# Gathering a mixture of experts' two tables in turn, set by set, in place of groups of eight

## The chip, the core and the metric

The kernel is one program on one NeuronCore of a Trainium2 chip. Its time is the device time of that core in microseconds (us), and lower is better. TensorE is called PE below, VectorE DVE, ScalarE ACT, GpSimd POOL and SyncE SP, as in the profile.

## What is computed

Two transformer blocks over 256 tokens with a width of 1024. The first ends in a layer of product-key experts (PEER), and that layer is what the change touches:

```python
def chunk(xc):                                     # 128 tokens
    q = (xc @ w_query).reshape(PEER_CHUNK, PEER_HEADS, 2, PEER_SUBKEY_DIM)
    s = jnp.einsum('chpd,hpnd->chpn', q, sub_keys).astype(jnp.float32)
    s1, i1 = lax.top_k(s[:, :, 0], PEER_TOPK)
    s2, i2 = lax.top_k(s[:, :, 1], PEER_TOPK)
    cand = (s1[..., :, None] + s2[..., None, :]).reshape(...)
    best, flat = lax.top_k(cand, PEER_TOPK)
    experts = i1[flat // PEER_TOPK] * PEER_N_KEYS + i2[flat % PEER_TOPK]
    g = jax.nn.softmax(best, axis=-1)
    act = jax.nn.gelu(jnp.einsum('cd,chkd->chk', xc, u[experts]), approximate=False)
    return jnp.einsum('chk,chkd->cd', g * act, v[experts])
```

There are 8 heads with 16 experts each, so each token has 128 slots, and each slot needs one row of 1024 floats of the table U and one of the table V. The routing (two top-16 searches over 128 keys, a third over the sums, and the search for the experts' numbers) decides which rows. Ahead of this layer stand two attentions, behind it a block with a feed-forward layer, a mixer, and another feed-forward layer.

## The kernel before

**Tiling.** Tokens lie on the 128 partitions, in two tiles (`tt` 0 and 1). A *set* is the rows that one slot of one tile needs of one table: 128 rows of 4 KB, 0.52 MB, one indirect DMA. There are 2 tiles x 128 slots x 2 tables = 512 sets. A *group* is eight slots (`GB = 8`), so there are 32 groups, and the loops of the engines run over them.

**Buffers.** Eight buffers of one set each hold the rows. Set number `n` of the list `SETS` goes to buffer `n % 8` (`rows_of`; the first 256 sets lie in `ring`, the later ones in `arena`). Before POOL issues set `n`, it waits until set `n - 8` is used (`used(pool, n - GB)`). Whoever reads a set last counts `rows_used[n % 8]` up.

**What is done with a set.** A U set is multiplied by the normalized tokens and summed, one dot product per token (`dot_rows`, on DVE, line 2026). When a group has its eight, ACT applies Gelu (`gelu_group`), DVE multiplies by the softmax weights (`gate_group`, line 2033), and ACT builds six diagonal matrices of the gates (`diag_group`). A V set is scaled by its gate and added up: slots 0, 1, 2 and 4, 5, 6 of a group by PE, as a product of the diagonal matrix and the rows (`sum_group`, line 1383), slots 3 and 7 by DVE (`add_row`, line 2043), as `on_pe` says. A U set of group `g` goes with V sets of group `g - 1`, whose gates are ready by then.

**Order before.** All is written by hand. POOL gathers eight U sets of a group, then the eight V sets of the group before (line 745). DVE does in each turn of its loop: two dot products, the gate of the group before, six dot products, then whatever routing is due, then the two additions. The routing of the later heads is spread over turns by the tables `KEYS_AT` (`top_keys`: turns 3, 4, 9, 10, 14, 16) and `ROUTE_AT` (`top_pairs`: turns 1, 5, 11, 18; `pick` and `normalize` one turn later), and turn 1 also holds the second tile's norm (`normed(1)`). In groups 2 to 10 PE computes the second tile's queries and key scores behind its sums. Each engine works its queue in order.

Of the kernel before, what the change touches and what calls it, by code (L numbers as in the profile page):

```python
# [25 lines left out]
QT = 2  # L26
# [71 lines left out]
def program(nc, t, out):  # L98

    ctx = ExitStack()  # L100
    with ctx:
# [107 lines left out]
        GB = 8  # L209
# [7 lines left out]
        SETS = [("u", 0)]  # L217
        for g in range(1, QT * GROUPS):
            SETS += [("u", g), ("v", g - 1)]
        SETS += [("v", QT * GROUPS - 1)]  # L220
        first_set = {group: GB * i for i, group in enumerate(SETS)}

        def set_of(kind, tt, slot):

            return first_set[kind, tt * GROUPS + slot // GB] + slot % GB
# [321 lines left out]
        def _(sp):  # L547
# [63 lines left out]
            def ffn_loads(f):  # L611
# [11 lines left out]
                def first(b, parity, c):  # L623
                    n = 3 * b + c
                    if f == 0 and n == 0:
                        for last in range(QT * SLOTS - GB, QT * SLOTS):
                            used(sp, last)
                    elif f == 0 and n == 2:
                        landed_set(sp, len(SETS) * GB - 2)
                    elif f == 0:  # L630
                        return
                    else:
                        mix_slot_used(len(MIX) - RING + n)
# [41 lines left out]
        def _(pool):  # L675
# [56 lines left out]
            for kind, group in SETS:  # L732
                tt, first = group // GROUPS, group % GROUPS * GB
                if (kind, group) == ("v", GROUPS):
                    final_scale(0)
                for i, (piece_tile, head, _) in enumerate(PIECES):
                    if kind == "u" and (tt, first) == (piece_tile, head * TOPK):
                        pool.wait_ge(routed.sem, i + 1)
                for slot in range(first, first + GB):
                    n = set_of(kind, tt, slot)  # L740
                    if n >= GB:
                        used(pool, n - GB)
                    elif n == 6:
                        pool.wait_ge(d_full.sem, d_at["wo", 1, 1] + 1)
                    gp.indirect_dma_start(out=rows_of(n), out_offset=None, in_=t["peer_" + kind][0],  # L745
                                          in_offset=bass.IndirectOffsetOnAxis(ap=expert[tt][:, slot:slot + 1], axis=0)).then_inc(rows_ld[n % GB], 16)

            for n in range(len(SETS) * GB - GB, len(SETS) * GB):
                used(pool, n)
# [10 lines left out]
        def _(sc_e):  # L760
# [196 lines left out]
            for group in range(QT * GROUPS):  # L957
                gelu_group(group)
                if group == NORM1_AT:
                    root(("h1", 1))  # L960
                if group == QUERY1_AT:
                    for b in range(2):
                        evac(("hnT", 1, b), lambda bank: [(hnT[:, 4 * b:4 * b + 4, P:2 * P], bank[:, :].rearrange("p (k n) -> p k n", k=4))])
# [661 lines left out]
        def _(ve):  # L1625
# [435 lines left out]
            for group in range(QT * GROUPS + 1):  # L2061
                tt, first = group // GROUPS, group % GROUPS * GB
                if group < QT * GROUPS:
                    if first == 0:
                        ve.wait_ge(hn_in_psum.sem, tt + 1)
                    dot_rows(tt, range(first, first + 2))
                if group:
                    gate_group(group - 1)
                if group < QT * GROUPS:
                    dot_rows(tt, range(first + 2, first + GB))  # L2070
# [7 lines left out]
                if group == NORM1_AT:  # L2078
                    normed(1)
                if group:  # L2080
                    tb, fb = divmod(group - 1, GROUPS)
                    for slot in range(fb * GB, fb * GB + GB):
                        if not on_pe(tb, slot):
                            add_row(tb, slot)
                    if fb == GROUPS - 1:
# [232 lines left out]
```

## Time and profile before

| | |
|---|---|
| time, median of 3 runs | 1595.07 us (1591.04 to 1599.96) |
| span of the profiled execution, first to last instruction | 1554.8 us |
| PE busy | 1233.7 us (79%) |
| DVE busy | 1047.1 us (67%) |
| POOL busy | 572.7 us (37%) |
| ACT busy | 426.1 us (27%) |
| moved by the software DMA queue (POOL's) | 306.26 MB |
| share of the chain that ended last | PE 59%, DMA 14%, POOL 11%, DVE 8% |

For the profiled execution the page gives the span; the median lies 40.3 us above it, and that difference is what lies around the span. A busy time is a sum over the whole program. The stage of the change is found by its line numbers: the gathers are line 745 of POOL, and they run from 217 to 946 us.

### The profile page before, as it was taken

How to read it: one execution, taken by the hardware profiler on the slowest of the kernel's cores; microseconds unless marked ns; L12 is line 12 of the kernel's file. 1: busy time of each engine (PE TensorE's matmuls, PEld its weight loads, DVE VectorE, ACT ScalarE, POOL GpSimd, SP SyncE). 2: the span in 40 equal slices, each digit the busy share in tenths (PEclk: the TensorE clock that was granted, in tenths of full speed). 3: DMA queues.
4: the chain of work that ended last, by engine and by line, in shares of the span. 5: the costliest groups of instructions: out<-in, count | busy, mean ns of one | idle time of the engine just before them, and what ended most of it. 6: DMA issues, size and time to landing. Idle time of an engine off the chain costs nothing.

```text
span 1554.8 us, 17801 instructions
## 1 busy us (share of the span) xinstructions
PE 1233.7 (79%) x6525; PEld 893.8 (57%) x6525; DVE 1047.1 (67%) x1923; ACT 426.1 (27%) x738; POOL 572.7 (37%) x626
## 2 busy tenths in 40 slices
PE   6988896667876564575556558999999999999997
PEld 4555574234443221232222225989989999899996
DVE  5767467878588666775665564677776777656556
ACT  1145313021102100200210113333335555344332
POOL 4100016667776666767777774010010000000000
PEclk9996898779888776877787779999999999899999
DMA  9834148999999999999999999678848556355561
GB/s 329 341 121 152 34 178 309 376 363 368 389 396 377 346 379 394 379 362 388 382 368 360 390 358 344 208 269 303 288 150 297 176 168 206 128 162 190 197 207 69
DMA packets 179710, 435.47 MB, mean 280 GB/s; under 512 B 13881, under 2 KB 84610, under 8 KB 179638
## 3 DMA queue, kind: packets, MB, share of 16 engines
q0 software_dynamic: 84384, 306.26, 51.9%
q1 hardware_dynamic: 94214, 126.18, 24.3%
q10 hardware_dynamic: 1040, 2.10, 0.4%
q8 instruction: 41, 0.67, 0.2%
q14 instruction: 31, 0.25, 0.0%
HBM read 433.44 MB, written 2.14 MB: 280 GB/s over the span
## 4 chain that ended last, share of the span: by engine, by line
PE 59%; DMA 14%; POOL 11%; DVE 8%; issue 6%; ACT 2%; SPq 0%; DVEq 0%; POOLq 0%
PE quad L1429 14%; PE quad_a L1383 8%; PE quad L1383 7%; PE quad_a L1534 7%; DMA arena<-in_peer_v_dram,arena 6%; POOL arena L745 6%; PE quad_a L1443 6%; DMA ring<-in_peer_v_dram,arena 5%; POOL ring L745 5%; PE quad_a L1139 3%; PE quad_a L1235 2%; PE quad L1217 2%; PE quad_a L1611 2%; DMA ring<-in_ffn_w_gu_dram 2%; PE quad_a L1599 1%
## 5 line engine op out<-in xcount | busy, mean ns | idle before, releaser
L1383 PE MATMUL quad_a<-arena 128*128 128x512 f32 x384 | 202.2, 691 | 147.6 <-DMA arena<-in_peer_v_dram,arena 147.6
L1383 PE MATMUL quad<-ring,arena 128*128 128x512 f32 x360 | 191.1, 695 | 111.5 <-DMA ring<-in_peer_v_dram,arena 108.1
L1383 PEld LDWEIGHTS quad_a<-arena 128*128 128x128 f32 x384 | 84.6, 225 | 264.6 <-issue 264.3
L745 POOL DMA_INDIRECT ring<-in_peer_u_dram,arena x136 | 137.8, 1013 | 206.2 <-DVE arena L2006 130.8
L1383 PEld LDWEIGHTS quad<-ring,arena 128*128 128x128 f32 x360 | 79.6, 226 | 216.0 <-issue 216.0
L1429 PE MATMUL quad<-u_hi,w_hi 128*128 128x256 f32 x704 | 199.1, 283 | 2.0 <-DVE u_lo L1926 2.0
L1429 PE MATMUL quad<-u_lo,w_hi 128*128 128x256 f32 x704 | 199.1, 283 | 0.0
L1429 PE MATMUL quad<-u_hi,w_lo 128*128 128x256 f32 x704 | 198.9, 283 | 0.0
L1884 DVE TENSOR_TENSOR w_lo<-ring,w_hi 128x2048 fp32r<-128x2048 f32 x66 | 150.7, 2289 | 52.0 <-ACT w_hi L929 51.7
L697 POOL DMA_DIRECT2D arena<-in_w_ada_dram x60 | 31.8, 531 | 400.2 <-DVE arena L1677 395.3
L2026 DVE CUSTOM_DVE_ANT_0 arena<-ring,quad 128x1024 f32<-128x1024 f32 x128 | 154.7, 1220 | 35.3 <-DMA ring<-in_peer_u_dram,arena 19.1
L2026 DVE CUSTOM_DVE_ANT_0 arena<-arena,quad_a 128x1024 f32<-128x1024 f32 x120 | 144.8, 1220 | 23.7 <-DMA arena<-in_peer_u_dram,arena 18.1
L923 ACT ACTIVATE arena<-ident,arena 128x128 f32<-128x128 f32 x192 | 59.6, 389 | 355.7 <-DVE arena L2033 355.7
L745 POOL DMA_INDIRECT arena<-in_peer_u_dram,arena x120 | 130.9, 1091 | 58.7 <-PE quad_a L1383 32.3
L745 POOL DMA_INDIRECT arena<-in_peer_v_dram,arena x136 | 129.7, 954 | 43.1 <-issue 39.4
L929 ACT ACTIVATE w_hi<-ring 128x2048 fp32r<-128x2048 f32 x66 | 126.0, 1914 | 68.6 <-DMA ring<-in_ffn_w_gu_dram 68.6
L1429 PEld LDWEIGHTS quad<-u_hi,w_hi 128*128 128x128 f32 x704 | 134.6, 191 | 4.0 <-issue 1.9
L1429 PEld LDWEIGHTS quad<-u_lo,w_hi 128*128 128x128 f32 x704 | 134.4, 191 | 1.5
L1429 PEld LDWEIGHTS quad<-u_hi,w_lo 128*128 128x128 f32 x704 | 134.4, 191 | 0.0
L745 POOL DMA_INDIRECT ring<-in_peer_v_dram,arena x120 | 113.1, 943 | 40.9 <-issue 36.0
L2043 DVE SCALAR_TENSOR_TENSOR hx<-arena,hx 128x1024 f32<-128x1024 f32 x34 | 43.8, 1289 | 116.8 <-DMA arena<-in_peer_v_dram,arena 116.6
L1534 PE MATMUL quad_a<-u_hi,w_lo 128*128 128x256 f32 x288 | 81.2, 282 | 0.0
(364 smaller groups left out, 2257.2 us busy)
## 6 DMA issues: line engine op xcount, KB each, us to landing
ring<-in_ffn_w_gu_dram SPq DMA_DIRECT2D x44, 1024.0 KB, 9.3
arena<-in_w_ada_dram POOLq DMA_DIRECT2D x60, 512.0 KB, 6.4
ring<-in_ffn_w_down_dram SPq DMA_DIRECT2D x22, 1024.0 KB, 5.0
ring<-in_w_mix_in_dram SPq DMA_DIRECT2D x20, 1024.0 KB, 6.3
arena<-in_peer_w_query_dram SPq DMA_DIRECT2D x4, 2048.0 KB, 7.9
ring<-in_w_ada_dram POOLq DMA_DIRECT2D x12, 512.0 KB, 10.5
arena<-in_w_in_dram SPq DMA_DIRECT2D x3, 2048.0 KB, 35.2
arena<-in_w_out_dram SPq DMA_DIRECT2D x2, 2048.0 KB, 10.8
```

The lines of the kernel that those rows point to most:

```text
L697: gp.dma_start(buffer, src).then_inc(ld_ada[i], 16)
L745: gp.indirect_dma_start(out=rows_of(n), out_offset=None, in_=t["peer_" + kind][0], in_offset=bass.IndirectOffsetOnAxis(ap=expert[tt][:, sl ...
L923: diag_ready.mark(ac.activation(diag[:, i % DIAGS], ident, ACT.Copy, scale=gate[tt][:, slot:slot + 1]))
L929: ac.activation(w_hi[slot], w_slots[slot], ACT.Copy).then_inc(hi_ready.sem, 1)
L1139: last = te.matmul(bank[0:ROWS[tt], 0:width], nT[:, k, COL0[tt]:COL0[tt] + ROWS[tt]], rhs[:, k], start=(k == 0), stop=(k == KD - 1))
L1383: last = te.matmul(sum_side[tt][:, cols], diag[:, i % DIAGS], rows_of(n)[:, cols], start=(slot == pe_slots[0]), stop=(slot == pe_slots[-1] ...
L1429: last = te.matmul(psum[c][:, w * SEQ:(w + 1) * SEQ], weight[a][:, k, (c % 2) * P:(c % 2 + 1) * P], (u_hi, u_lo)[b][:, k], start=(k == 0 a ...
L1443: last = te.matmul(psum[4 + 2 * tt + n][:, :], (h_hi, h_lo)[a][:, c, tt * P:(tt + 1) * P], weight[b][:, c % 2, n * 512:(n + 1) * 512], sta ...
L1534: last = te.matmul(bank[:, a * SEQ:(a + 1) * SEQ], w[i][:, k, cols], u[j][:, k], start=start, stop=stop)
L1884: v.tensor_tensor(w_lo[slot], w_slots[slot], w_hi[slot].bitcast(F32), ALU.subtract).then_inc(lo_ready.sem, 1)
L2026: v.tensor_tensor_reduce(out=prod[:, slot % 2], in0=rows_of(n), in1=hn_side[tt], scale=1.0, scalar=0.0, op0=ALU.mult, op1=ALU.add, accum_o ...
L2043: v.scalar_tensor_tensor(out=hx[:, tt], in0=rows_of(n), scalar=gate[tt][:, slot:slot + 1], in1=hx[:, tt], op0=ALU.mult, op1=ALU.add).then_ ...
```

## The change

The list `SETS` no longer has groups of eight in it but single sets: eight U sets first, then one U set and one V set in turn, the V set being eight slots behind, and eight V sets last. With eight buffers, U sets then use the even buffers and V sets the odd ones, except at both ends. In a turn of DVE's loop the gate product comes first, then four dot products, the addition of slot 3, the routing that is due, four dot products, and the addition of slot 7. On ACT the root of the second tile's norm moves ahead of the Gelu of its group.

```diff
-        SETS = [("u", 0)]
-        for g in range(1, QT * GROUPS):
-            SETS += [("u", g), ("v", g - 1)]
-        SETS += [("v", QT * GROUPS - 1)]
+        SETS = [("u", 0, slot) for slot in range(GB)]
+        for at in range(GB, QT * SLOTS):
+            SETS += [("u", *divmod(at, SLOTS)), ("v", *divmod(at - GB, SLOTS))]
+        SETS += [("v", *divmod(at, SLOTS)) for at in range(QT * SLOTS - GB, QT * SLOTS)]
...
             for group in range(QT * GROUPS):
-                gelu_group(group)
                 if group == NORM1_AT:
                     root(("h1", 1))
+                gelu_group(group)
...
             for group in range(QT * GROUPS + 1):
                 tt, first = group // GROUPS, group % GROUPS * GB
+                if group:
+                    gate_group(group - 1)
+                    tb, fb = (group - 1) // GROUPS, (group - 1) % GROUPS * GB
                 if group < QT * GROUPS:
                     if first == 0:
                         ve.wait_ge(hn_in_psum.sem, tt + 1)
-                    dot_rows(tt, range(first, first + 2))
+                    dot_rows(tt, range(first, first + 4))
                 if group:
-                    gate_group(group - 1)
-                if group < QT * GROUPS:
-                    dot_rows(tt, range(first + 2, first + GB))
+                    add_row(tb, fb + 3)
                 if group in KEYS_AT:
                     top_keys(*KEYS_AT[group])
...
                 if group == NORM1_AT:
                     normed(1)
+                if group < QT * GROUPS:
+                    dot_rows(tt, range(first + 4, first + GB))
                 if group:
-                    tb, fb = divmod(group - 1, GROUPS)
-                    for slot in range(fb * GB, fb * GB + GB):
-                        if not on_pe(tb, slot):
-                            add_row(tb, slot)
-                    if fb == GROUPS - 1:
+                    add_row(tb, fb + 7)
+                    if fb == SLOTS - GB:
                         add_sum(tb)
```

POOL's loop is rewritten to walk the new list; its waits for the routing stay at the same U slots.

POOL's queue, early in the stage. `rows_used0` to `rows_used7` are the counts of the eight buffers; each gather waits for the buffer it fills. Before:

```order
L745 DMA ring<-in_peer_u_dram,arena 128x1024 [waits rows_used6]
L745 DMA ring<-in_peer_u_dram,arena 128x1024 [waits rows_used7]
L745 DMA ring<-in_peer_v_dram,arena 128x1024 [waits rows_used0]
L745 DMA ring<-in_peer_v_dram,arena 128x1024 [waits rows_used1]
L745 DMA ring<-in_peer_v_dram,arena 128x1024 [waits rows_used2]
L745 DMA ring<-in_peer_v_dram,arena 128x1024 [waits rows_used3]
```

The same six places now:

```order
L742 DMA ring<-in_peer_u_dram,arena 128x1024 [waits rows_used6]
L742 DMA ring<-in_peer_v_dram,arena 128x1024 [waits rows_used7]
L742 DMA ring<-in_peer_u_dram,arena 128x1024 [waits rows_used0]
L742 DMA ring<-in_peer_v_dram,arena 128x1024 [waits rows_used1]
L742 DMA ring<-in_peer_u_dram,arena 128x1024 [waits rows_used2]
L742 DMA ring<-in_peer_v_dram,arena 128x1024 [waits rows_used3]
```

A U set now fills a buffer that a U set left, and a V set one that a V set left.

DVE's queue at the `top_keys` of turn 3. `ISA` is a dot product with its read-out behind it, `MAX` to `MAX_INDEX` the search, `SCALAR_TENSOR_TENSOR hx` an addition. Before:

```order
L2026 ISA arena<-ring,quad 128x1024
L2026 ISA arena 128x1
L1931 MAX arena<-arena 128x8 x4
L1934 MAX_INDEX arena<-arena 128x8 x4
L1937 MATCH_REPLACE arena<-arena 128x128 x4
L1940 MAX arena<-arena 128x8 x4
L1943 MAX_INDEX arena<-arena 128x8 x4
L2043 SCALAR_TENSOR_TENSOR hx<-ring,arena,hx 128x1024 x2
```

Now:

```order
L2040 SCALAR_TENSOR_TENSOR hx<-ring,arena,hx 128x1024
L1928 MAX arena<-arena 128x8 x4
L1931 MAX_INDEX arena<-arena 128x8 x4
L1934 MATCH_REPLACE arena<-arena 128x128 x4
L1937 MAX arena<-arena 128x8 x4
L1940 MAX_INDEX arena<-arena 128x8 x4
L2023 ISA arena<-ring,quad 128x1024
L2023 ISA arena 128x1
```

The search stood between the turn's last dot product and its first addition, and now stands between its first addition and its fifth dot product.

DVE's queue where a turn begins (turn 3). `TENSOR_TENSOR arena 128x8` is the gate product. Before:

```order
L2043 SCALAR_TENSOR_TENSOR hx<-ring,arena,hx 128x1024 x2
L2026 ISA arena<-ring,quad 128x1024
L2026 ISA arena 128x1
L2026 ISA arena<-ring,quad 128x1024
L2026 ISA arena 128x1
L2033 TENSOR_TENSOR arena<-arena 128x8
```

Now:

```order
L2023 ISA arena<-ring,quad 128x1024
L2023 ISA arena 128x1
L2040 SCALAR_TENSOR_TENSOR hx<-ring,arena,hx 128x1024
L2030 TENSOR_TENSOR arena<-arena 128x8
L2023 ISA arena<-ring,quad 128x1024
```

Ahead of the gate product stood two dot products of the new group, and now stands the addition of the old group's slot 7.

## Rows read from the trace of the kernel before

**Rows 1.** DMA queues between 240 and 940 us: packets, MB, share of sixteen engines
```profile
q0 software_dynamic: 71035, 258.66, 97.1%
```

**Rows 2.** Timeline of POOL: start, us, operation, [idle, releaser]; both ends
```profile
217.16 1.03 POOL L745 DMA_INDIRECT ring<-in_peer_u_dram,arena  x1 [130.81 <-DVE arena L2006]
...
946.34 0.94 POOL L745 DMA_INDIRECT arena<-in_peer_v_dram,arena  x1 [0.30 <-issue]
```

**Rows 3.** Timeline of POOL at 480 us: no wait, two releases by PE
```profile
479.14 0.94 POOL L745 DMA_INDIRECT ring<-in_peer_v_dram,arena  x1 [0.30 <-issue]
...
483.48 0.94 POOL L745 DMA_INDIRECT ring<-in_peer_u_dram,arena  x1 [1.71 <-PE quad L1383]
485.20 0.94 POOL L745 DMA_INDIRECT ring<-in_peer_u_dram,arena  x1 [0.78 <-PE quad L1383]
```

**Rows 4.** Waits of POOL, 240 to 950 us: total, times, longest
```profile
POOL ring L745 <- PE quad L1383: 34.4, 42, 2.0
POOL arena L745 <- PE quad_a L1383: 34.0, 44, 3.4
POOL ring L745 <- DVE hx L2043: 6.9, 3, 2.5
...
POOL arena L745 <- DVE hx L2043: 1.5, 1, 1.5
```

**Rows 5.** Windows: stretch, length, busy us by engine (times), PEclk, DMA share, GB/s
```profile
487.00:495.00 8.00, 3.97 (x16) 2.10 (x14) 5.92 (x10) 4.50 (x9) 6.17 (x7) 1.00 0.90 298
...
470.00:480.00 10.00, 4.22 (x14) 2.34 (x13) 9.36 (x37) 3.69 (x6) 7.56 (x9) 0.77 1.02 409
```

**Rows 6.** Timeline of PE, and two windows (columns of rows 5)
```profile
470.76 0.28 PE L1235 MATMUL quad_a<-arena 128*128 128x128 f32 x1
476.82 13.26 PE L1383 MATMUL quad<-ring,arena 128*128 128x512 f32 x24 [5.78 <-DMA ring<-in_peer_v_dram,arena]
...
484.00:488.00 4.00, 4.00 (x11) 1.80 (x10) 1.44 (x2) 0.00 (x0) 2.67 (x3) 1.00 0.95 331
...
476.00:482.00 6.00, 5.18 (x6) 2.16 (x7) 5.69 (x42) 3.53 (x5) 4.10 (x5) 0.50 1.03 415
```

**Rows 7.** All gathers (line 745): from issue to landing
```profile
DMA to landing us min/median/max: 4.1/6.2/10.7
```

**Rows 8.** Dot product; DVE timeline: blocks and the addition behind each
```profile
L2026 DVE CUSTOM_DVE_ANT_0 arena<-ring,quad 128x1024 f32<-128x1024 f32 x128 | 154.7, 1220 | 35.3 <-DMA ring<-in_peer_u_dram,arena 19.1 <-ACT quad L905 7.5 <-issue 3.7
...
255.50 0.19 DVE L1959 CAST arena<-arena 128x64 f32<-128x64 uint32 x1
...
261.94 2.67 DVE L2043 SCALAR_TENSOR_TENSOR hx<-ring,arena,hx 128x1024 f32<-128x1024 f32 x2
...
276.50 0.18 DVE L1987 CAST ring<-arena 128x32 bf16<-128x32 uint32 x1
...
283.75 1.28 DVE L2043 SCALAR_TENSOR_TENSOR hx<-ring,arena,hx 128x1024 f32<-128x1024 f32 x1
...
499.47 0.19 DVE L1987 CAST ring<-arena 128x64 bf16<-128x64 uint32 x1
...
508.52 2.67 DVE L2043 SCALAR_TENSOR_TENSOR hx<-ring,arena,hx 128x1024 f32<-128x1024 f32 x2
...
546.30 0.87 DVE L1931 MAX8 arena<-arena 128x8 f32<-128x128 f32 x4
...
551.64 1.28 DVE L2043 SCALAR_TENSOR_TENSOR hx<-ring,arena,hx 128x1024 f32<-128x1024 f32 x1
```

**Rows 9.** DVE and POOL at 415 us: an addition, an issue beside it
```profile
415.20 1.28 DVE L2043 SCALAR_TENSOR_TENSOR hx<-ring,arena,hx 128x1024 f32<-128x1024 f32 x1 [3.93 <-DMA ring<-in_peer_v_dram,arena]
...
415.52 1.78 POOL L745 DMA_INDIRECT ring<-in_peer_u_dram,arena  x1 [0.30 <-PE quad L1383]
```

**Rows 10.** DVE and POOL in the first group: gate, waiting gather
```profile
248.44 0.17 DVE L2033 TENSOR_TENSOR arena<-arena 128x8 f32<-128x8 f32 x1 [5.02 <-ACT arena L912]
...
250.14 0.94 POOL L745 DMA_INDIRECT ring<-in_peer_v_dram,arena  x1 [4.62 <-DVE arena L2026]
```

More of the change, by code:

```diff
@@ L215, in program @@
         diag = area(arena, 31776, DIAGS * P).rearrange("p (b n) -> p b n", b=DIAGS)
-        SETS = [("u", 0)]
-        for g in range(1, QT * GROUPS):
-            SETS += [("u", g), ("v", g - 1)]
-        SETS += [("v", QT * GROUPS - 1)]
-        first_set = {group: GB * i for i, group in enumerate(SETS)}
+        SETS = [("u", 0, slot) for slot in range(GB)]
+        for at in range(GB, QT * SLOTS):
+            SETS += [("u", *divmod(at, SLOTS)), ("v", *divmod(at - GB, SLOTS))]
+        SETS += [("v", *divmod(at, SLOTS)) for at in range(QT * SLOTS - GB, QT * SLOTS)]
+        set_at = {name: n for n, name in enumerate(SETS)}
         def set_of(kind, tt, slot):
-            return first_set[kind, tt * GROUPS + slot // GB] + slot % GB
+            return set_at[kind, tt, slot]
         def rows_of(n):
@@ L628, in first @@
                     elif f == 0 and n == 2:
-                        landed_set(sp, len(SETS) * GB - 2)
+                        landed_set(sp, len(SETS) - 2)
                     elif f == 0:
@@ L731, in _ @@
             pool.wait_ge(a_full.sem, a_at["ps", 0, 1] + 1)
-            for kind, group in SETS:
-                tt, first = group // GROUPS, group % GROUPS * GB
-                if (kind, group) == ("v", GROUPS):
+            for n, (kind, tt, slot) in enumerate(SETS):
+                if (kind, tt, slot) == ("v", 1, 0):
                     final_scale(0)
                 for i, (piece_tile, head, _) in enumerate(PIECES):
-                    if kind == "u" and (tt, first) == (piece_tile, head * TOPK):
+                    if (kind, tt, slot) == ("u", piece_tile, head * TOPK):
                         pool.wait_ge(routed.sem, i + 1)
[L739 to L748, printed above, removed]
+                if n >= GB:
+                    used(pool, n - GB)
+                elif n == 6:
+                    pool.wait_ge(d_full.sem, d_at["wo", 1, 1] + 1)
+                gp.indirect_dma_start(out=rows_of(n), out_offset=None, in_=t["peer_" + kind][0],
+                                      in_offset=bass.IndirectOffsetOnAxis(ap=expert[tt][:, slot:slot + 1], axis=0)).then_inc(rows_ld[n % GB], 16)
+            for n in range(len(SETS) - GB, len(SETS)):
                 used(pool, n)
```

## The prediction

> **What bounds the kernel now.** I read the page first: no engine is busy throughout, PE at most, 79% of the span (the table above). The table of slices then shows one stretch of some 730 us in which the DMA engines are busy nine tenths and more, while PE, DVE and POOL are not. This is the expert stage: the software DMA queue alone takes 97.1% of the sixteen engines between 240 and 940 us [rows 1]. The change touches nothing else, so the whole question is how long that stage lasts.
>
> The stage is a chain on POOL: it issues 512 gathers of 0.52 MB in a fixed order, the first at 217.16 us and the last at 946.34 us [rows 2], 729.2 us for 511 steps. A step without a wait is 0.94 us of issuing and 0.30 us between, 1.24 us [rows 3]; 511 of these are 635 us. So 94 us are something else, and the POOL rows tell what: waits for PE (34.4 + 34.0 us over 86 rows, of which 0.30 each is the ordinary gap, and 1.2 us in three more: 43.8 us net), waits for DVE's row additions (6.9 + 1.5 us over 4, 7.2 net) [rows 4], 11.5 us of waits for dot products nearly all in the first two groups, and 29.5 us by which 48 issues last longer than 0.94 us (the sum over the 512 issue rows; one is in [rows 9]).
>
> The DMA engines could go faster than they do: with a full queue they move 409 GB/s, that is 1.28 us per set, but 298 GB/s for 8 us after POOL has stalled [rows 5]. POOL's 1.24 us and the queue's 1.28 us are nearly equal, so what POOL loses is hardly made up: a stall of POOL is a loss of the stage.
>
> Why it waits for PE: at 476.82 us PE has been idle for 5.78 us when the first V row lands, and its clock is at 1.2 GHz (0.50) until 482 us; only then 2.4 GHz (1.00) [rows 6]. At the high clock a row takes 1.72 us, the distance of the issues at 483.48 and 485.20 us, both released by PE [rows 3]; at the low one twice that, 3.4 us. Meanwhile V rows land every 1.28 us, and the U gathers that need their buffers wait: 0.46, 1.41 and 0.48 us net in this group. The pattern is in nearly all 31 groups, 1.4 us in the mean.
>
> **The change, part by part.** (1) Order of gathers. Every set still waits for the set eight before it. In the old order a U set waits for a V set and the reverse; now U waits for the U four slots before it, V for such a V. V rows then land every 2.6 us, against 1.72 us of PE, in place of every 1.28 us. The 43.8 us of waits for PE should mostly go. What stays: 3.1 us in the group in which two weight loads of 1 MB each join the queue, and what PE still lags. PE now has a pause of about 3.4 us at each slot that DVE takes and so may fall to 1.2 GHz at times, and in groups 2 to 10 it has query columns between two groups. Bounds: 0 if it stays warm, 31 us (1 us a group) if every third row or so is cold; I take 5 us, as three rows at 3.4 us just fit a cycle. Gain: 43.8 - 3.1 - 5 = 35.7 us.
>
> (2) Place of the routing. This is the part against the change. From issue to landing a gather takes 6.2 us in the middle [rows 7]. When a V set of slot 3 lands, at t = 0, its issue began at -6.2 us, and the gather nine places later, U of slot 0 of the next group, is due 9 x 1.24 us after that: at +5.0 us, or +5.6 us with one prolonged issue between. It needs the buffer of slot 4 of this group. DVE adds the row of slot 3 (1.28 us), then runs the routing block B, and only then does the dot product of slot 4 (1.22 us [rows 8]) and some 0.3 us of signals: +2.8 us + B. So POOL stalls B - 2.8 us. Before, the block stood between slot 7's dot product and slot 3's addition; the V set of slot 3 lands four sets after that dot product, so 4 us more were free, and only the long blocks made POOL wait, by the 7.2 us above.
>
> The blocks, from their first row to the addition behind them [rows 8]: top_keys 5.34 us, six times; top_pairs with four heads 5.4 us (its rows look the same in time), three times; pick and normalize with four heads 9.02 us, three times; the first group's top_pairs and normed 6.44 us; the second's pick 7.25 us. Stalls: 9 x 2.6 + 3 x 6.2 + 3.6 + 4.5 = 50 us. Bounds: if the queue is shallow and landing takes 4.1 us, its least [rows 7], the due time is 2.1 us later and 14 blocks cost 21 us; if each block costs its full length, 89 us, for which landing would have to take some 9 us throughout (the longest is 10.7). I take 50, from the middle landing time. Less the old 7.2 us: a net loss of 43 us.
>
> (3) Gate products first. The gate needs ScalarE's Gelu of the group before. The addition of slot 7 now lies between, 1.28 us where two dot products lay; the V row that waits for the gate lands three sets (3.9 us) after the last dot product, so this costs nothing in a steady group. In the first it does: the gate comes at 248.44 us, held by ScalarE's other work, and two dot products that ran before it now follow; POOL already waited until 250.14 us [rows 10]. Now the ninth gather onward waits for those dot products, and the V sets among them for a cold PE. That is 5 us more (bounds 1 and 8).
>
> (4) POOL's prolonged issues. At 415.20 us an addition begins, reads two SBUF operands and ends at 416.48 us; an issue of POOL that began 0.32 us into it ends 0.82 us behind it, 1.78 us in place of 0.94 [rows 9]. 48 issues are so prolonged, 0.61 us each. With POOL seldom stalled, about 60 of the 64 additions should meet an issue: 36 us, 7 us more (bounds 0 and 10). The Trainium skill's page "SBUF — State Buffer", section "SBUF: two separate sides", says that descriptors for a DMA issued from GpSimd cannot be written while DVE holds the port pair that the two share; its example is a copy in a 2-port mode, the trace shows the delay beside a two-operand fp32 addition. By that page the transfer engines starve rather than compete, and the sum would treat it as here; no other time comes out.
>
> ScalarE gets one more table load in the first group, inside a wait. All that follows 946 us moves as a whole.
>
> **Sum.** -35.7 + 43 + 5 + 7 = +19 us. On the profiled span: 1554.8 + 19 = 1574 us. The median of 1595.07 us lies 40.3 us above that span; I carry this over: 1614 us, 1.2% slower.
>
> **The rivals.** (a) *The blocks hide after all.* The queue is drained slightly each group, since POOL is slower than 1.28 us with its prolonged issues; then landing takes near 4.1 us and each block is 2.1 us cheaper. For it speaks the small difference of 1.24 and 1.28 us; against it, the middle of 6.2 us over 512 gathers, stalls included. Price: 19 - 29 = -10 us, 1585 us. This one ends on the other side; it decides from a landing time below 5.5 us. (b) *Halfway*: blocks at 36 us and the start without loss, 1597 us. (c) *A cold PE becomes the pace.* With rows at 2.6 us and pauses near 3.4 us it sits at 1.2 GHz: six rows of 3.4 us are 20.4 us of a group of 21, and the query groups stall POOL. For it: the clock fell within 5 us of the last matmul [rows 6]; against it: PE is never idle that long while it lags. Price 26 us more: 1640 us. The skill's page "TensorE: Matmul & The Clock Gate", section "HAM oscillation", describes such a loop, short matmul bursts between DMA waits that each start slow; that is this rival, and the trace shows it for the old order, in which each V run starts at 1.2 GHz. (d) That the order is not what the words say is excluded by the listings above.
>
> **How the numbers follow.** Forecast (1603 to 1628 us) 0.46; (a) 0.2; (b) 0.18; (c) 0.16. Range 1584 to 1642 us, to hold 8 in 10: it takes in (a) and (c) at their prices. A measurement of this kernel can tell about 0.5%, 8 us. Faster by more: 0.22, most of (a) and a little of (b). Within: 0.18. Slower: 0.60.
>
> **What would show it.** The first and last gather should lie 748 us apart in place of 729. POOL's waits for PE should fall from 70 us gross to under 25; its waits for DVE's dot products should rise from 13 to 60 us and more, with single waits of 2.5 us behind top_keys and 6 us behind pick. Groups without routing should take some 21.3 us, those before took 22.5. DMA rates should dip behind the blocks and nowhere else. I am wrong if waits behind top_keys are under 1 us, if PE's clock stays at 0.50 through groups, or if the plain groups are not shorter.

## The result and the profile after

| | time, us | against before |
|---|---|---|
| before | 1598.9 median (1591.0 to 1601.5, 7 runs) | |
| changed | 1607.5 median (1603.9 to 1609.6, 7 runs) | 1.0059 (1.0039 to 1.008) |

The change costs 0.6%, 8.6 us. The forecast was 1614 us, which is 19 us or 1.2% more than before. The sign is right and the time lies 6.5 us off, but the effect is about half of the one forecast, and its terms did not come out as they were priced. The first thing to see is a line of the page that was not in question: the span. The changed kernel's page says

```profile
span 1605.8 us, 17805 instructions
```

which is 1.7 us under its median time. A second profile of the kernel before, unchanged, says

```profile
span 1597.2 us, 17801 instructions
```

again 1.7 us under the median. So the 40.3 us that I took for work around the span are not there. The first profiled execution of before was 42 us quicker than the second, and none of the 52 timed executions of that kernel took less than 1583 us. So all terms that I measured for the prediction were measured in an unusual execution. The second profile is the right thing to compare with.

The ends of the gather stage, second profile of before, POOL's timeline (columns as in [rows 2]):

```profile
218.04 1.03 POOL L745 DMA_INDIRECT ring<-in_peer_u_dram,arena  x1 [132.58 <-DVE arena L2006]
...
987.22 0.94 POOL L745 DMA_INDIRECT arena<-in_peer_v_dram,arena  x1 [0.30 <-issue]
```

and of the changed kernel:

```profile
215.81 1.03 POOL L742 DMA_INDIRECT ring<-in_peer_u_dram,arena  x1 [130.61 <-DVE arena L2003]
...
998.42 1.74 POOL L742 DMA_INDIRECT arena<-in_peer_v_dram,arena  x1 [0.30 <-issue]
```

The stage takes 769.2 us and 782.6 us: +13.4. The 8.6 us of the spans are this, less 2.2 us before the stage and 2.6 us behind it. Where POOL's time goes, the 0.30 us of an ordinary gap taken off each wait, by what the waiting gather's buffer was last read by:

| us | before, first profile | before, second profile | changed |
|---|---|---|---|
| first to last gather | 729.2 | 769.2 | 782.6 |
| waits for dot products | 11.5 | 18.5 | 69.9 |
| waits for DVE's additions | 7.5 | 26.3 | 0 |
| waits for PE | 43.8 | 54.7 | 47.9 |
| prolonged issues | 29.5 (48) | 33.1 (47) | 27.0 (48) |

The same in the profile's own waits, POOL of the changed kernel from 240 to 1000 us, to hold against [rows 4]:

```profile
POOL ring L742 <- DVE arena L2023: 52.6, 10, 12.9
POOL arena L742 <- remote: 20.3, 8, 3.8
POOL arena L742 <- DVE arena L2023: 11.5, 2, 6.0
POOL arena L742 <- PE quad_a L1380: 9.2, 6, 2.4
POOL ring L742 <- remote: 8.9, 4, 2.8
POOL ring L742 <- PE quad L1380: 6.1, 2, 5.8
```

"DVE arena L2023" are the dot products: few waits, and long. "remote" is a release for which the profile has no instruction that ended just then. The software queue's share, [rows 1], falls to 91.0% between 240 and 980 us (92.8% in the second profile of before):

```profile
q0 software_dynamic: 69720, 253.88, 91.0%
```

**The blocks.** POOL's timeline at four of them, the gather of slot 0 each time:

```profile
318.19 0.94 POOL L742 DMA_INDIRECT ring<-in_peer_u_dram,arena  x1 [5.51 <-DVE arena L2023]
...
398.13 0.94 POOL L742 DMA_INDIRECT ring<-in_peer_u_dram,arena  x1 [6.99 <-DVE arena L2023]
...
470.11 0.94 POOL L742 DMA_INDIRECT ring<-in_peer_u_dram,arena  x1 [2.20 <-DVE arena L2023]
...
544.61 0.94 POOL L742 DMA_INDIRECT ring<-in_peer_u_dram,arena  x1 [6.01 <-DVE arena L2023]
```

They stand behind top_keys of turn 3, pick of turn 6, top_keys of turn 9, pick of turn 12. The windows below show the dip of the transfers behind the first of them (316 to 322 us), and a full queue in a plain stretch (840 to 850 us):

```profile
316.00:322.00 6.00, 5.41 (x37) 4.26 (x36) 5.96 (x11) 0.21 (x1) 2.90 (x4) 1.00 0.53 189
...
840.00:850.00 10.00, 6.85 (x13) 2.69 (x12) 6.05 (x9) 0.00 (x0) 7.81 (x8) 0.83 1.02 404
```

Why do 318.19 and 470.11 differ, with the same work ahead of them? DVE's timeline in the turn of the first:

```profile
309.29 0.86 DVE L1928 MAX8 arena<-arena 128x8 f32<-128x128 f32 x4
...
312.54 0.87 DVE L1937 MAX8 arena<-arena 128x8 f32<-128x128 f32 x4
315.01 0.09 DVE L1940 MATCH_VALUE_LOAD arena<-arena 128x8 f32 x1 [1.59 <-remote]
...
316.19 1.22 DVE L2023 CUSTOM_DVE_ANT_0 arena<-ring,quad 128x1024 f32<-128x1024 f32 x1
```

Here DVE idles 1.59 us inside the search, although it waits only for its own step before, done at 313.41 us. This block takes 6.9 us, that at 463.27 us 5.3. In the second profile of before nine blocks hold 40 us of such idle time (the block of turn 4 is 10.5 us long, and two of its rows stand below), in the changed kernel five hold 11 us, in the first profile of before none:

```profile
339.69 0.87 DVE L1940 MAX8 arena<-arena 128x8 f32<-128x128 f32 x4 [3.27 <-remote]
...
342.55 0.09 DVE L1943 MATCH_VALUE_LOAD arena<-arena 128x8 f32 x1 [1.99 <-remote]
```

The longer blocks are why waits for additions are 26.3 us in the second profile and 7.5 in the first. PE's counts (the signals by which an instruction tells the others that it is done) are late in the same way. In the changed kernel:

```profile
743.38 7.08 PE L1380 MATMUL quad_a<-arena 128*128 128x512 f32 x12 [3.16 <-DMA arena<-in_peer_v_dram,arena]
...
748.24 0.95 POOL L742 DMA_INDIRECT arena<-in_peer_v_dram,arena  x1 [1.67 <-PE quad_a L1380]
749.50 0.94 POOL L742 DMA_INDIRECT arena<-in_peer_u_dram,arena  x1 [0.30 <-issue]
...
753.26 0.95 POOL L742 DMA_INDIRECT arena<-in_peer_v_dram,arena  x1 [2.82 <-remote]
```

The row for which the gather of 753.26 us waits ended with 748.75 us, inside the 7.08 us; its count came at 753.0. Worked out from the trace's records of the counts, of which some are missing, each matched to a row of PE and to the gather that waits for it: over 1 us late are 0 of 186 in the first profile of before, 14 of 109 in the second and 20 of 111 in the changed kernel, by 4.5 us at most.

### The profile page after: what moved, and what is told of

Read it like the earlier page. It is cut to its first block, busy times and chain, and to the rows that moved or that the text cites. A ratio compares the mean times of both kernels' runs of the same rounds, so it can differ in the third digit from the quotient of the medians.

```text
span 1605.8 us, 17805 instructions
## 1 busy us (share of the span) xinstructions
PE 1285.4 (80%) x6525; PEld 892.9 (56%) x6525; DVE 1048.0 (65%) x1923; ACT 426.5 (27%) x739; POOL 573.0 (36%) x626
## 4 chain that ended last, share of the span: by engine, by line
PE 44%; POOL 22%; issue 11%; DVE 10%; DMA 8%; ACT 2%; another core or an unknown queue 2%; SPq 0%; DVEq 0%; POOLq 0%
PE quad L1426 13%; POOL arena L742 13%; POOL ring L742 9%; PE quad_a L1531 6%; PE quad_a L1440 6%; PE quad_a L1136 3%; DMA arena<-in_peer_v_dram,arena 2%; PE quad_a L1232 2%; DMA ring<-in_peer_v_dram,arena 2%; PE quad L1214 2%; DMA ring<-in_ffn_w_gu_dram 2%; DMA ring<-in_peer_u_dram,arena 2%; PE quad_a L1608 2%; PE quad_a L1596 1%
## 5 line engine op out<-in xcount | busy, mean ns | idle before, releaser
L1380 PE MATMUL quad_a<-arena 128*128 128x512 f32 x384 | 227.0, 741 | 126.7 <-DMA arena<-in_peer_v_dram,arena 85.0
L1380 PE MATMUL quad<-ring,arena 128*128 128x512 f32 x372 | 218.1, 732 | 123.6 <-DMA ring<-in_peer_v_dram,arena 100.2
L2023 DVE CUSTOM_DVE_ANT_0 arena<-arena,quad_a 128x1024 f32<-128x1024 f32 x124 | 150.6, 1221 | 134.3 <-DMA arena<-in_peer_u_dram,arena 122.3
L2023 DVE CUSTOM_DVE_ANT_0 arena<-ring,quad 128x1024 f32<-128x1024 f32 x128 | 153.1, 1219 | 109.3 <-DMA ring<-in_peer_u_dram,arena 84.6
L742 POOL DMA_INDIRECT ring<-in_peer_u_dram,arena x132 | 131.6, 997 | 228.1 <-DVE arena L2003 130.6
L1881 DVE TENSOR_TENSOR w_lo<-ring,w_hi 128x2048 fp32r<-128x2048 f32 x66 | 150.7, 2290 | 51.7 <-ACT w_hi L926 51.3
L909 ACT ACTIVATE arena<-arena 128x8 f32<-128x8 f32 x32 | 6.7, 210 | 584.5 <-DVE arena L2023 322.4
L742 POOL DMA_INDIRECT ring<-in_peer_v_dram,arena x124 | 123.3, 995 | 53.5 <-issue 38.4
L742 POOL DMA_INDIRECT arena<-in_peer_u_dram,arena x124 | 124.0, 1000 | 50.0 <-issue 38.5
L1674 DVE SCALAR_TENSOR_TENSOR arena<-arena,c_act 128x1024 f32<-128x1024 f32 x56 | 70.8, 1279 | 3.9 <-DMA arena<-in_w_ada_dram 3.8
```

What stands on the lines that cost most here:

```text
L1380: last = te.matmul(sum_side[tt][:, cols], diag[:, i % DIAGS], rows_of(n)[:, cols], start=(slot == pe_slots[0]), stop=(slot == pe_slots[-1] ...
L1674: ada_used.mark(v.scalar_tensor_tensor(out=ada_sum[s][m], in0=buffer, scalar=c_act[:, k:k + 1], in1=ada_sum[s][m], op0=ALU.mult, op1=ALU.add))
L1881: v.tensor_tensor(w_lo[slot], w_slots[slot], w_hi[slot].bitcast(F32), ALU.subtract).then_inc(lo_ready.sem, 1)
L2023: v.tensor_tensor_reduce(out=prod[:, slot % 2], in0=rows_of(n), in1=hn_side[tt], scale=1.0, scalar=0.0, op0=ALU.mult, op1=ALU.add, accum_o ...
```

## The experiments

Each leaves nothing of the computation out. "Before" is timed beside each.

**Second profiles.** Both kernels again, unchanged.

> The kernel before, unchanged, for a second profile. The first one had a span of 1554.8 us while its timed runs had a median near 1598 us; the profile after has 1605.8 us against 1607.5. Theory A: the first profiled execution was 40 us quicker than the kernel usually is, in the gather stage; then this span is 1590 to 1602 us and the first and last gather lie some 770 us apart, not 729. Theory B: the profile is faithful and some 40 us of a timed run lie outside the span; then the span is 1550 to 1560 us again.

> The changed kernel, unchanged, for a second profile on the same chip as the others. Both theories: a span of 1600 to 1610 us. What it tells is how far the single waits of POOL repeat: I expect the waits behind the routing blocks (5 to 7 us each, 12 of them) within 1 us of the first profile, and the waits on PE to vary by several us in sum.

Measured: 1598.9 us for before with a stage of 769.2 us; 1615.1 us for the changed kernel with 784.0 (dot products 72.4, additions 0, PE 51.3 us). Theory A holds: the first profile of before does not repeat. The sums of the changed kernel's waits repeat within 4 us, but its span of 1613.4 us lies above the 1600 to 1610 us expected, and this one execution is 1.2% above the median of before beside it. Its single waits did not repeat within 1 us either: that behind the block of turn 4 went from 6.5 to 1.0 us, that of turn 11 from 0.6 to 5.8. Which blocks are stretched changes from one execution to the next.

**Block at the end of the turn**, behind the eighth dot product and ahead of the addition of slot 7.

```diff
                 if group:
                     add_row(tb, fb + 3)
-                if group in KEYS_AT:
-                    top_keys(*KEYS_AT[group])
...
                 if group < QT * GROUPS:
                     dot_rows(tt, range(first + 4, first + GB))
+                if group in KEYS_AT:
+                    top_keys(*KEYS_AT[group])
...
                 if group:
                     add_row(tb, fb + 7)
```

> The changed kernel with the routing block moved behind the fifth to eighth dot product, where it stood before, ahead of the addition of slot 7; the gathers stay in turn. Theory S: with sets in turn DVE is wanted every 1.3 us wherever it is, so the place of the block in the turn matters little; the same waits come at other slots, and the time is that of the changed kernel within 8 us. Rival P, the place in the middle is what costs: 25 to 40 us faster.

Measured: 1647.1 us, 1.0327 (1.0284 to 1.037). Neither theory holds. The stalls move over to the V side: POOL waits 71.5 us for additions, 72.6 for PE and 23.8 for dot products. Two of the waits for additions on its timeline:

```profile
307.26 0.94 POOL L742 DMA_INDIRECT ring<-in_peer_v_dram,arena  x1 [5.53 <-DVE hx L2040]
...
418.86 0.94 POOL L742 DMA_INDIRECT ring<-in_peer_v_dram,arena  x1 [7.63 <-DVE hx L2040]
```

With gathers in turn each table has four buffers, so DVE may not be away for long from either the dot products or the additions.

**Routing dealt out**: the same steps, one to four of them behind each dot product and addition in place of a block. Shown is the first half of a turn.

```diff
+                some = SOME.get(group, 1)
...
-                    dot_rows(tt, range(first, first + 4))
+                    for slot in range(first, first + 4):
+                        dot_rows(tt, [slot])
+                        for _ in itertools.islice(due, some):
+                            pass
```

> The changed kernel, but the later heads' routing does not stand in one block in the middle of a turn: its steps are dealt out, one behind each dot product and addition (four for pick and normalize). Nothing is left out. Theory S, a gather waits because the routing block holds back the dot product of slot 4: the 12 waits of 1 to 7 us at slot 0 go, 40 to 50 us of POOL's waits for DVE, and the time falls from 1607 to 1560 to 1575 us. Rival R, the waits only hide others (PE at 1.2 GHz, a full transfer queue): POOL waits for PE instead, and the time falls by under 10 us.

Measured: 1588.7 us over 10 runs, 0.9958 (0.9932 to 0.9985), 19 us under the changed kernel and faster than before. Waits for dot products fall by 43 us to 26.8. So the blocks are what makes the changed kernel slower than before. But less than half of the 43 us reaches the time, since waits for PE rise from 47.9 to 75.3 us. POOL from 240 to 1000 us:

```profile
POOL arena L743 <- remote: 25.6, 9, 3.8
POOL ring L743 <- PE quad L1381: 21.2, 9, 7.4
POOL ring L743 <- remote: 17.0, 7, 3.3
POOL ring L743 <- DVE arena L2050: 16.9, 4, 13.3
POOL arena L743 <- PE quad_a L1381: 11.8, 11, 2.7
```

**The same in the old order** of gathers: routing dealt out behind dot products 3 to 8 of a turn.

> The kernel before with the routing dealt out behind the third to eighth dot product of a turn, gathers in groups of eight as before. Its second profile has 26 us of waits for DVE's additions behind the long blocks. Theory S: these go and the waits for PE stay, 1595 to 1570 to 1582 us. Rival R: PE's waits grow by as much, and the time stays within 8 us of 1595.

Measured: 1600.3 us, 1.0061 (1.0038 to 1.0083). Rival R has the time, but not by its reason. Waits for additions fall from 26.3 to 5.1 us and those for PE to 33.2, but those for dot products rise to 56.8, and 60 prolonged issues take 37.5 us. The likely reason is that eight U sets land one behind the other at about DVE's own pace of 1.22 us a dot product, so that any work dealt between holds them back. Dealing out paid only with gathers in turn.

**DVE's new place for the block alone**, in the old order of gathers:

```diff
-                    dot_rows(tt, range(first + 2, first + GB))
+                    dot_rows(tt, range(first + 2, first + 4))
                 if group in KEYS_AT:
                     top_keys(*KEYS_AT[group])
...
+                if group < QT * GROUPS:
+                    dot_rows(tt, range(first + 4, first + GB))
```

> The kernel before, in groups of eight, with the routing block moved to the middle of the eight dot products (behind four) and ScalarE's root moved as in the change; nothing is left out. It does the place of the block alone. In the old order eight U sets land in a row at 1.24 us while DVE needs 1.22 us for each, so a block of B in their middle holds back every later dot product; the next V sets need the buffers that these leave, and the first four V sets behind need none of them. Theory S (a block stalls POOL by its length less the slack behind it): the V set of slot 4 is due 8 gathers behind the U set of slot 4, 9.9 us, less 6.2 us of landing and 1.5 us of dot product, a slack of 2.2 us: nine blocks of 3.1 us, three of 6.8 and two more, some 55 us of waits for dot products, less the 26 us of waits for additions that the second look at the kernel before shows: 1610 to 1630 us. Rival R (the place only matters together with gathers in turn): within 5 us of the kernel before, 1590 to 1600 us, and waits for dot products under 35 us.

Measured: 1615.9 us, 1.0143 (1.0122 to 1.0165), dot products 84.8 us, additions 0.6, PE 37.9. Theory S has the time, rival R is out. The place of the block costs 1.4% by itself (ScalarE's root, which moved with it, is a single step). POOL's waits:

```profile
POOL ring L745 <- DVE arena L2026: 66.3, 22, 11.6
```

**A warm PE.** 8 products of zeros (128 columns) behind slots 2 and 6 of each group, in the dealt-out version and in the changed kernel; 12 ahead of each V run in the old order. They add nothing to the sums.

```diff
                     last.then_inc(rows_used[n % GB], 1)
+                    if slot % 4 == 2 and slot != pe_slots[-1]:
+                        keep_busy(tt, 8)
```

> The kernel with sets in turn and the routing dealt out, and in addition eight small products of a zero matrix behind the rows of slots 2 and 6, in which PE had a pause of 3 us; they add zero to the sums, and nothing is left out. In the run without them POOL still waited 75 us for PE, two thirds of it at slots 0 and 4, the first row behind such a pause. Theory C, these waits come from rows done at 1.2 GHz: the granted clock between 250 and 970 us rises from 0.83 to 0.95 or more, the waits for PE fall under 35 us, and the time from 1588 to 1545 to 1560 us. Rival D, the waits come from the pace of rows as such (buffers of V in a circle of four) whatever the clock: the clock rises, the time stays within 8 us or grows by the extra work.

> The changed kernel with the same eight zero products behind the rows of slots 2 and 6 and nothing else. Theory C: its 48 to 51 us of waits for PE fall to 15 to 25 us, its 70 us of waits for DVE's dot products stay, the time falls from 1607 to 1575 to 1590 us. Rival D: 1600 us or more.

> The kernel before, with twelve zero products ahead of each run of V rows, which PE starts when the fourth U row of the following group has landed, some 6 us ahead of the first V row; nothing is left out. Theory C: the V run starts at 2.4 GHz, POOL's waits for PE fall from 44 to 55 us to under 20, and the time from 1595 to 1560 to 1575 us. Rival D: the waits come from V rows landing every 1.3 us against 1.7 us of a row even at 2.4 GHz; then 1588 us or more.

Measured: 1612.6, 1623.3 and 1607.3 us; 1.0149 (1.0101 to 1.0198), 1.0189 (1.0137 to 1.0241) and 1.0108 (1.0071 to 1.0145). The windows from 300 to 940 us, changed kernel and then the one with the zeros, show that the granted clock rose from 0.83 to 0.93, in vain:

```profile
300.00:940.00 640.00, 418.10 (x941) 176.80 (x940) 407.55 (x911) 81.05 (x218) 423.73 (x428) 0.83 0.93 351
```

```profile
300.00:940.00 640.00, 460.92 (x1728) 256.06 (x1727) 398.62 (x897) 79.07 (x211) 409.09 (x417) 0.93 0.92 342
```

Waits for PE grew in all three: 75 to 101, 48 to 76, 55 to 90 us. The zeros are work too, so the turns have to be told apart. In turns 2 to 11 of the dealt-out version, where PE also computes queries, POOL's waits for PE rise from 31.0 to 56.9 us. From turn 12 on they are 44.5 us without the zeros and 44.7 with them (35.7 and 38.6 in the changed kernel). There the clock rose from 0.83 to 0.94, dealt-out version without and with the zeros:

```profile
560.00:940.00 380.00, 238.40 (x410) 88.61 (x408) 235.11 (x454) 45.63 (x129) 261.48 (x266) 0.83 0.97 368
```

```profile
560.00:940.00 380.00, 265.28 (x921) 138.06 (x922) 235.51 (x457) 45.64 (x129) 259.81 (x264) 0.94 0.98 367
```

Rows at the full clock are released late all the same; the dealt-out version with zeros at 744 us, PE and POOL:

```profile
744.46 1.96 PE L1388 MATMUL quad_a<-arena 128*128 128x512 f32 x4 [1.36 <-DMA arena<-in_peer_v_dram,arena]
...
747.02 1.96 PE L1388 MATMUL quad_a<-arena 128*128 128x512 f32 x4 [0.60 <-issue]
...
749.94 0.94 POOL L746 DMA_INDIRECT arena<-in_peer_v_dram,arena  x1 [2.26 <-remote]
```

So a cold PE is not what these waits come from, at least from turn 12 on. The Trainium skill's page "TensorE: Matmul & The Clock Gate", section "HAM oscillation", counts the low clock as time lost in a loop of short bursts; here the trace shows such bursts, and raising the clock by the zeros gave none of it back.

**Release by another product.** Each V row is followed by one product of zeros, and this one counts the buffer as used.

```diff
+                    if slot != pe_slots[-1]:
+                        last = te.matmul(sum_side[tt][:, 0:P], zeros, ident, start=False, stop=False, skip_group_check=True)
                     last.then_inc(rows_used[n % GB], 1)
```

> The changed kernel, in which each V row of PE is followed by one small product of zeros (128 columns) into the same sums, and this one, not the row's last product, counts the buffer as used; nothing is left out. It costs PE 192 times about 0.25 to 0.5 us, and holds the release back by so much. Theory L1 (the late releases belong to the row's own last product, which is counted late when its result is): the releases stay late, 1 in 5 by over 1 us, POOL's waits for PE 48 to 60 us, and the time lies at 1607 to 1620 us. Rival L2 (the count is late because PE stands still behind it, waiting for the next row's data, and is made only when the next instruction moves): then the small product, right behind the row, changes nothing of that, since it is itself the last before the stand; same time. Rival L3 (a fault of large products alone): the release by a small product comes in time, waits for PE fall under 25 us, and the time to 1585 to 1600 us. The run tells L3 from the other two.

Measured: 1607.6 us, 1.0099 (1.0072 to 1.0125), waits for PE 50.0 us, 25 of 120 recorded counts over 1 us late. L3 falls. The run does not tell L1 from L2, and since DVE's own steps show the same lateness, the cause is not in PE's products alone. It stays open.

**Gate product behind two dot products again**, in the changed kernel:

```diff
-                if group:
-                    gate_group(group - 1)
                 if group < QT * GROUPS:
-                    dot_rows(tt, range(first, first + 4))
+                    dot_rows(tt, range(first, first + 2))
+                if group:
+                    gate_group(group - 1)
+                if group < QT * GROUPS:
+                    dot_rows(tt, range(first + 2, first + 4))
```

> The changed kernel, with the gate product behind two dot products again, as before; nothing is left out. Theory G, the prediction's term for gate first: this gives up to 5 us back in the first group and costs nothing in a steady one, so 1602 to 1607 us. Rival H, by the trace of the changed kernel, in which the waits at the start were only 1 us longer than before: the place of the gate is nearly free at the start, but each V set of a group needs the gate, the first lands four sets behind the last dot product of its group, and now two dot products more (2.4 us) stand ahead of the gate, so PE begins a group later; where PE already lags this adds up to 1 us a group: 1607 to 1630 us, with POOL's waits for PE above 55 us in place of 48.

Measured: 1629.7 us, 1.0223 (1.0205 to 1.024), 22 us above the changed kernel (26 by the ratios). Rival H has it, at the upper end of its range: waits for PE 109.0 us in place of 47.9. DVE, ACT, PE and POOL in one group:

```profile
749.46 0.08 DVE L2023 DVE_READ_ACCUMULATOR2_ANT arena<- 128x1 f32 x1
...
752.02 0.16 DVE L2030 TENSOR_TENSOR arena<-arena 128x8 f32<-128x8 f32 x1
752.22 1.86 ACT L920 ACTIVATE arena<-ident,arena 128x128 f32<-128x128 f32 x6 [4.99 <-issue]
...
752.67 7.08 PE L1380 MATMUL quad_a<-arena 128*128 128x512 f32 x12 [6.25 <-ACT arena L920]
...
756.59 0.95 POOL L742 DMA_INDIRECT arena<-in_peer_v_dram,arena  x1 [3.69 <-PE quad_a L1380]
```

PE stands idle for the diagonals, which wait for the gate, which waits behind two dot products that wait for their U sets to land. The same holds in every group: the first V row starts within 0.5 us of the end of its diagonal in 32 of 32 groups (within 0.1 us in 31), against 9 of 32 in the changed kernel and 11 in the dealt-out version. And in this profile no recorded count of a row is over 1 us late (0 of 156), and the routing blocks of turns 1 to 19 hold no idle time of over 0.3 us. So POOL's waits at the first V buffer of a group, 2.3 to 5.5 us net in 26 of 31 groups, are this chain.

**V sets ten slots behind U sets**, in the dealt-out version, to give that chain air. Slot 3 is added behind the sixth dot product, slot 7 behind the second of the next turn.

```diff
+        SETS += [("u", 0, slot) for slot in range(GB, GB + 2)]
-        for at in range(GB, QT * SLOTS):
-            SETS += [("u", *divmod(at, SLOTS)), ("v", *divmod(at - GB, SLOTS))]
+        for at in range(GB + 2, QT * SLOTS):
+            SETS += [("u", *divmod(at, SLOTS)), ("v", *divmod(at - GB - 2, SLOTS))]
...
+                    if k == 1 and group > 1:
+                        ta, fa = (group - 2) // GROUPS, (group - 2) % GROUPS * GB
+                        add_row(ta, fa + 7)
```

> The version with gathers in turn and the routing dealt out behind dot products and additions, and in it the V sets ten slots behind the U sets in place of eight (ten U sets first, ten V sets last; the addition of slot 3 behind the sixth dot product of a turn, that of slot 7 behind the second of the next); nothing is left out. Undoing gate-first alone made POOL wait 109 us for PE, 3 us at the first V buffer of nearly each group, since PE had to wait for the gates. Theory V (part of the waits for PE that are left with gate first, 48 us in the changed kernel and 75 us with the routing dealt out, is still that chain from the last dot product over Gelu, gate and diagonals to the first V row): two slots more are 5 us of air for it, the waits for PE fall to 40 us or less, and the time to 1560 to 1580 us. Rival W (the gates are there in time already; what is left are rows at the low clock and releases that come late): waits for PE stay at 65 to 90 us, the start gains 2 to 5 us by ten U sets first at most, and the time stays within 6 us of 1589 us.

Measured: 1575.1 us, 0.9894 (0.9854 to 0.9933): 1.1% faster than before, the best of all, and by the ratios 0.6% better than the dealt-out version. Theory V has the time, though waits for PE fall only to 56.1 us, not to 40. PE's waits for the diagonals tell the cause; PE from 240 to 1000 us in the dealt-out version, and in this one:

```profile
PE quad_a L1381 <- ACT arena L921: 30.5, 8, 8.0
...
PE quad L1381 <- ACT arena L921: 15.9, 5, 3.9
```

```profile
PE quad L1382 <- ACT arena L922: 9.0, 3, 4.3
...
PE quad_a L1382 <- ACT arena L922: 4.2, 2, 3.3
```

46.4 us over 13 waits become 13.2 over 5, and the first V row starts right behind its diagonal in only 1 of 32 groups. The stage takes 750.9 us against 762.7. What POOL still waits for PE is now mostly "remote", 42.3 us gross over 16 waits; 26 of 110 recorded counts are over 1 us late.

## Why the prediction was right, and where it was wrong

The parts of the change, undone one by one, give a ladder of ratios against before, in which the order of the gathers and the gate's place are told apart:

| | ratio | step |
|---|---|---|
| before | 1 | |
| block in the middle | 1.0143 | +1.4% |
| and gathers in turn | 1.0223 | +0.8% |
| and gate first (the change) | 1.0059 | -1.6% |

(The third also moves slot 3's addition ahead of the block, which gathers in turn need. The last step joins ratios that were timed beside different runs of before.)

1. **Order of gathers: wrong.** The prediction said "the 43.8 us of waits for PE should mostly go", -35.7 us. Against the second profile they went from 54.7 to 47.9. That PE's rows would no longer be too slow for the landings held where rows follow one another: POOL's waits behind the rows of slots 1 and 2 fell from 28.0 to 6.7 us. But those behind slot 0 went from 21.8 to 26.0 and those behind slots 4 to 6 from 5.2 to 15.1. Two things were missing from the sum. One is the late counts, absent from the profile that it was read from: of the 47.9 us, some 28 stand at 15 gathers that began over 1 us after the end of the row that they waited for (some 15 at nine gathers in the second profile of before). The other is the second thing that a V row waits for, its gate: without the gate's new place the new order raises the waits for PE to 109 us.
2. **Place of the routing: the total right, its parts not.** Forecast 50 us of stalls behind blocks, measured 48 over ten waits, and 69.9 us of waits for dot products where "60 and more" was said. The block with pick cost 6.7, 5.7 and 5.2 us (forecast 6.2). But B - 2.8 us was too dear for an undisturbed top_keys or top_pairs of 5.3 us: 1.9 and 1.2 us in turns 9 and 14, under 1 in turns 10, 11 and 16, as was turn 1. It foresaw nothing of the idle time that stretched those of turns 3, 4, 5 and 18 to 6.9, 8.6, 8.4 and 8.0 us (waits of 5.2, 6.5, 4.9 and 5.7 us). Two errors cancelled. The "old 7.2 us" to be taken off was 26.3.
3. **Gate first: wrong in sign.** "This costs nothing in a steady group", and 5 us at the start. The start cost 1 us (its two waits were 6.2 and 11.7 us, now 6.2 and 12.6), and in a steady group it is worth most of 22 to 26 us. I had reckoned when the gate comes as it would stand in the new place, and never what the old place would do with the new order.
4. **Prolonged issues: wrong.** +7 us was said, it is -6: 48 issues, not 60, at 0.56 us. Why fewer issues met an addition than I had counted was not tested. Prolonged issues are in all runs, from 26 (block at the end of the turn) to 60 (dealt out in the old order). The Trainium skill's page "SBUF — State Buffer", section "SBUF: two separate sides", has GpSimd and DVE share a port pair; the trace agrees in so far as issues were prolonged in every kernel, most of them beside an addition (40 of 48 in the first profile of before).
5. **The 40.3 us around the span: wrong**, 1.7 us. The rest was gather time that the first profile did not have. With the four terms measured, +51.4 - 26.3 - 6.8 - 6.1 = +12.2 us, of a stage that grew by 13.4.

So the near hit is luck in good part. Against these terms the forecast was 28.9 us too good on PE, 22.9 us too dear on the blocks and the start, and 13.1 us too dear on the prolonged issues.

Of what was to show it: first to last gather took 782.6 us in place of 748, and PE waits did not fall under 25. Groups without routing were said to take 21.3 us. They take 20.3 to 21.6 us where hardly anything waits for PE, but 23 and more where it does. Over groups 21 to 30 the mean is 23.1 us, against 23.0 in the second profile of before: the plain groups did not get shorter, which the prediction had named as a sign of being wrong. Another such sign, waits under 1 us behind top_keys, is met by two of the six. The rates dip behind the blocks, but also behind late counts (229 GB/s from 753 to 757 us, behind the wait shown above).

Rival (a) is out: its blocks would have cost 21 us. Rival (b) is out by its terms (blocks at 36 us); these add up to 1595 us, not to the 1597 given. Rival (c) is out twice, by the clock of 0.83 and by the warm runs.

## What to carry to other kernels

When two streams share a ring of buffers in turn, price every chain that releases a buffer, not only the one that released it before: here gate and diagonals came to light only once the rows no longer lagged. Dealing out the long blocks of an engine that must free buffers paid here, but only in the order in which the landings were further apart than the engine's work on one. And hold the profiled span against the timed runs first; if a kernel's profile and its median differ by 40 us while another's do not, take a second profile before reading terms out of the first.

## What the hardware showed unexpectedly

Counts of a finished instruction reach a waiting engine up to 5 us late in most of the profiled executions, on PE's rows (4.9 us at most) as on DVE's own steps (4.6 us), and in others not at all: of the recorded counts of rows, 0 of 186 are over 1 us late in the first profile of before, 0 of 156 with the gate late. The 42 us between the two profiles of the kernel before go with it: nine routing blocks were longer by 40 us in all, and waits for additions and PE rose by 30 us. An execution without it can still be long for another reason (a span of 1634 us with the gate late).

What brings it about is open: neither PE's clock nor the kind of product that carries the count changed it. One rival is untested. The two executions without late counts also lost the fewest records of counts (14288 and 11266 are in their traces, 9123 to 10645 in all others), so the recording itself may have a part in it. The timed executions lie at the long end all the same: those of before took 1583 us and more.
